# Mixture-of-experts encoder block: expert passes of 32 slots in four column groups, summed in PSUM

## The edit

- A pass has 32 slots in place of 64. The table of passes keeps its bound rule `E + SEQ * TOP_K // SLOTS - 1`, now 63.
- Gate and up are multiplied in one go: four matmuls of 32 stationary columns (gate left, gate right, up left, up right) go to four column groups of the array, into one PSUM bank. The down product puts even and odd rows of the contraction and both halves into four groups, and the spreading matmul sums over even and odd. The gather uses four groups of 256 columns.
- Gate and up share one eviction, one turn and one addition of the biases.
- The residual stream is put into four PSUM banks by matmuls with the identity, and every pass's spreading matmul and the down biases accumulate there; VectorE's additions to the stream are gone.
- The ring's size and the order of the transfers' issue stay; the units of gate and up now alternate.

The core of the diff (left out: names and places of buffers and constants, the arithmetic of the table of passes):

```diff
-SLOTS = 64
+SLOTS = 32
...
-SP_BANK = (7, 6, 3, 5)
+X_BANK, ROWS_BANK, TURNED_BANK, Y_BANK = 0, 1, 2, 3
+SUM_BANK = (4, 5, 6, 7)
...
-        banks = [ctx.enter_context(nc.psum_tensor(f"bank{i}", [P, 512], F32)) for i in range(8)]
+        banks = [ctx.enter_context(nc.psum_tensor(f"bank{i}", [P, 512], F32)) for i in range(4)]
+        sums = [ctx.enter_context(nc.psum_tensor(f"sums{c}", [P, 2 * 512], F32)) for c in range(TC)]
+        banks += [sums[c][:, n * 512:(n + 1) * 512] for c in range(TC) for n in range(2)]
...
-        w_by_unit = [(w, 2 * j) for w in (w_gate, w_up, w_down) for j in range(4)]
+        w_by_unit = [(w, 2 * j) for j in range(4) for w in (w_gate, w_up)] + [(w_down, 2 * j) for j in range(4)]
...
+            def rows_out(n):
+                act.wait_ge(gathered, n)
+                act.activation(xrow, banks[X_BANK][:, 0:256], ACT.Copy).then_inc(xrow_ready, 1)
+
             def one_pass(p, first):
-                act.wait_ge(unit_used[3], p + 1)
+                act.wait_ge(unit_used[7], p + 1)
                 if not first:
-                    act.wait_ge(gate_turned, p)
-                act.activation(grow, banks[1][:, :], ACT.Copy).then_inc(grow_ready, 1)
-                act.wait_ge(gate_clamped, p + 1)
-                act.activation(sg, g, ACT.Sigmoid, scale=ALPHA).then_inc(sig_ready, 1)
+                    act.wait_ge(gu_turned, p)
+                act.activation(gurow, banks[ROWS_BANK][:, :], ACT.Copy).then_inc(gurow_ready, 1)
                 if first:
                     act.wait_ge(biases_done, 1)
                     act.dma_start(bd, b_down[0].rearrange("e (j n) -> e j n", j=2)).then_inc(bd_in, 16)
                     act.wait_ge(biases_done, 2)
-                    act.activation(bias_p[:, 1, :, :].rearrange("p m q -> p (m q)"), banks[7][:, 0:FC * TABLE],
+                    act.activation(bias_of(1), banks[TURNED_BANK][:, :].rearrange("p (h m q) -> p h m q", h=2, q=TABLE),
                                    ACT.Copy).then_inc(biasu_ready, 1)
-                act.wait_ge(unit_used[7], p + 1)
-                act.activation(urow, banks[2][:, :], ACT.Copy).then_inc(urow_ready, 1)
                 act.wait_ge(G_turned, p + 1)
-                act.activation(GT, banks[6][:, 0:SEQ], ACT.Copy).then_inc(GT_ready, 1)
+                act.activation(GT, banks[Y_BANK][:, 0:SEQ], ACT.Copy).then_inc(GT_ready, 1)
+                act.wait_ge(gate_clamped, p + 1)
+                act.activation(sg, g_part, ACT.Sigmoid, scale=ALPHA).then_inc(sig_ready, 1)
                 rows_out(p + 2)
                 act.wait_ge(unit_used[UNITS - 1], p + 1)
-                act.activation(yrows, banks[3][:, :], ACT.Copy).then_inc(yrows_ready, 1)
-
-            def rows_out(n):
-                act.wait_ge(gathered, n)
-                act.activation(xrow, banks[0][:, :], ACT.Copy).then_inc(xrow_ready, 1)
+                act.activation(yrows, banks[Y_BANK][:, :], ACT.Copy).then_inc(yrows_ready, 1)
...
+            for c in range(TC):
+                for n in range(2):
+                    pe.matmul(banks[SUM_BANK[2 * c + n]], ident, acc[:, c, n * 512:(n + 1) * 512], start=True, stop=False,
+                              skip_group_check=True)
...
@@ -798,147 +815,135 @@
 
                 pe.wait_ge(S_ready, n)
                 for c in range(TC):
+                    for q in range(4):
+                        last = pe.matmul(banks[X_BANK][q * SLOTS:(q + 1) * SLOTS, 0:256], S[:, c, :],
+                                         xs[:, c, q * 256:(q + 1) * 256], start=(c == 0), stop=(c == TC - 1))
+                last.then_inc(gathered, 1)
+
+            def turn_x(n):
+
+                pe.wait_ge(xrow_ready, n)
+                for m in range(2):
+                    last = pe.transpose(banks[X_BANK][:, 256 + m * P:256 + (m + 1) * P], xrow[:, m * P:(m + 1) * P], ident)
+                last.then_inc(xrow_turned, 1)
+
+            def gates_and_ups(landed, odd):
+
+                for j in range(4):
+                    for u in (2 * j, 2 * j + 1):
+                        pe.wait_ge(unit_in[u], landed)
+                    for kk in range(2):
+                        k = 2 * j + kk
+                        x_k = xT[:, kk * P + j * SLOTS:kk * P + (j + 1) * SLOTS]
+                        for side in range(2):
+                            for half in range(2):
+                                at = kk * F + half * 512
+                                q = 2 * side + half
+                                last = pe.matmul(banks[ROWS_BANK][q * SLOTS:(q + 1) * SLOTS, :], x_k,
+                                                 unit(2 * j + side, odd)[:, at:at + 512],
+                                                 start=(k == 0), stop=(k == KC - 1))
+                            if kk == 1:
+                                last.then_inc(unit_used[2 * j + side], 1)
+
+            def downs(landed):
+
+                for j in range(4):
+                    u = 8 + j
+                    pe.wait_ge(unit_in[u], landed)
                     for half in range(2):
-                        last = pe.matmul(banks[0][half * SLOTS:(half + 1) * SLOTS, :], S[:, c, :],
-                                         xs[:, c, half * 512:(half + 1) * 512], start=(c == 0), stop=(c == TC - 1))
-                last.then_inc(gathered, 1)
-
-            def product(bank, src, units, landed, odd=False):
-
-
-                for u in units:
-                    pe.wait_ge(unit_in[u], landed)
-                    for kk in range(2):
-                        k = 2 * (u % 4) + kk
-                        for half in range(2):
+                        for kk in range(2):
+                            k = 2 * j + kk
+                            q = 2 * half + kk
                             at = kk * F + half * 512
-                            last = pe.matmul(banks[bank][half * SLOTS:(half + 1) * SLOTS, :], src(k),
-                                             unit(u, odd)[:, at:at + 512], start=(k == 0), stop=(k == KC - 1))
+                            last = pe.matmul(banks[Y_BANK][q * SLOTS:(q + 1) * SLOTS, :],
+                                             act_t[:, act_at(k):act_at(k) + SLOTS],
+                                             unit(u)[:, at:at + 512], start=(j == 0), stop=(j == 3))
                     last.then_inc(unit_used[u], 1)
 
-            def turn(bank, src, done):
-
-                for m in range(FC // 2):
-                    last = pe.transpose(banks[bank][:, m * P:(m + 1) * P], src[:, m * P:(m + 1) * P], ident)
-                last.then_inc(done, 1)
-
-            def turn_slots(p, first):
-
-                if not first:
-                    pe.wait_ge(added[1], p + 1)
+            def act_at(k):
+
+                return (k % 4) * 2 * SLOTS + (k // 4) * SLOTS
+
+            def turn_gu(p):
+
+                pe.wait_ge(gurow_ready, p + 1)
+                for m in range(4):
+                    last = pe.transpose(banks[TURNED_BANK][:, m * P:(m + 1) * P], gurow[:, m * P:(m + 1) * P], ident)
+                last.then_inc(gu_turned, 1)
+
+            def turn_gates(p):
+
                 pe.wait_ge(G_ready, p + 1)
                 for c in range(TC):
-                    last = pe.transpose(banks[6][:, c * P:(c + 1) * P], G[:, c, :], ident)
+                    last = pe.transpose(banks[Y_BANK][:, c * P:(c + 1) * P], G[:, c, :], ident)
                 last.then_inc(G_turned, 1)
 
-            def spread_results(p, tiles):
-
-
-                pe.wait_ge(GT_ready, p)
-                pe.wait_ge(yrows_ready, p)
-                pe.wait_ge(up_biased, p)
-                for i in tiles:
-                    c, n = i // 2, i % 2
-                    pe.wait_ge(added[i], p)
-                    half = slice(n * SLOTS, (n + 1) * SLOTS)
-                    pe.matmul(banks[SP_BANK[i]][:, :], GT[half, c * P:(c + 1) * P], yrows[half, :],
-                              start=True, stop=True).then_inc(spread[i], 1)
-
-            def biases(j, b, landed):
+            def spread(n, last=False):
+
+                pe.wait_ge(GT_ready, n)
+                pe.wait_ge(yrows_ready, n)
+                for c in range(TC):
+                    for half in range(2):
+                        rows = slice(half * 2 * SLOTS, (half + 1) * 2 * SLOTS)
+                        out_of = pe.matmul(banks[SUM_BANK[2 * c + half]], GT[rows, c * P:(c + 1) * P], yrows[rows, :],
+                                           start=False, stop=last, skip_group_check=True)
+                    if last:
+                        out_of.then_inc(sums_done, 1)
+
+            def biases(bank, b, landed):
 
                 pe.wait_ge(landed, 16)
                 for m in range(FC):
-                    last = pe.matmul(banks[3 if j == 0 else 7][:, m * TABLE:(m + 1) * TABLE],
+                    last = pe.matmul(banks[bank][:, m * TABLE:(m + 1) * TABLE],
                                      b[:, m * P:(m + 1) * P], oh[:, :], start=True, stop=True)
```

(223 more changed lines are left out.)

100 lines of the change are left out of this document (45 added, 55 removed).

## The computation

```python
def moe_ffn(h, w_router, b_router, w_gate, b_gate, w_up, b_up, w_down, b_down):
    logits = (h @ w_router + b_router)
    top_vals, top_idx = lax.top_k(logits, 4)
    gates = jax.nn.softmax(top_vals, axis=-1)
    # for each expert e and each token routed to it, xb = h[token]:
        g = jnp.minimum(xb @ w_gate[e] + b_gate[e], 7.0)
        u = jnp.clip(xb @ w_up[e] + b_up[e], -7.0, 7.0)
        act = (u + 1.0) * (g * jax.nn.sigmoid(1.702 * g))
        y[token] += (act @ w_down[e] + b_down[e]) * gate
x = x + y
return rms_norm(x, final_norm)
```

## Where the time went without the edit

| | |
|---|---|
| time, median of 3 runs | 1189.03 us (1187.29 to 1191.11) |
| span of the profiled execution | 1185.6 us |
| TensorE matmuls busy | 1137.8 us (96%) |
| VectorE busy | 342.1 us (29%) |
| ScalarE busy | 162.9 us (14%) |
| DMA, moved in the span | 420.62 MB, mean 355 GB/s |
| share of the chain that ended last | PE 78%, DMA queue's own 9%, VectorE 6%, DMA 4% |

### One profiled run, no edit

How to read it: one execution, slowest core, us unless ns; L and a number is a source line. 1 busy time by engine, 2 the same in 40 slices (tenths; PEclk the granted TensorE clock), 3 DMA queues, 4 the chain that set the end, 5 groups by cost and what they waited for, 6 DMA issues and landing times.

```text
span 1185.6 us, 14579 instructions
## 1 busy us (share of the span) xinstructions
PE 1137.8 (96%) x5079; PEld 428.8 (36%) x5080; DVE 342.1 (29%) x802; ACT 162.9 (14%) x326; POOL 14.8 (1%) x39
## 2 busy tenths in 40 slices
PE   7999969999999999999999998999999999999996
PEld 4556533333333333333333332333333333333332
DVE  3245431222233222322222223222222222222223
ACT  1123211111111111111111110111111111111111
POOL 1100000000000000000000000000000000000000
PEclk9999979999999999999999998999999999999998
DMA  9933149929999959999998998999999999999995
GB/s 326 406 153 142 62 175 386 410 86 402 410 410 409 409 205 399 410 409 410 410 410 325 345 410 337 401 410 410 409 409 410 410 409 409 410 410 410 410 409 208
DMA packets 113491, 420.62 MB, mean 355 GB/s; under 512 B 8008, under 2 KB 9184, under 8 KB 113472
## 3 DMA queue, kind: packets, MB, share of 16 engines
q1 hardware_dynamic: 111808, 419.73, 89.7%
q10 hardware_dynamic: 1664, 0.62, 0.2%
HBM read 419.28 MB, written 1.05 MB: 355 GB/s over the span
## 4 chain that ended last, share of the span: by engine, by line
PE 78%; SPq 9%; DVE 6%; DMA 4%; issue 2%; ACT 1%; DVEq 0%; POOL 0%; POOLq 0%; ACTq 0%
PE bank L815 53%; SPq L345 8%; PE bank L844 7%; PE bank L648 5%; PE bank L822 4%; DMA ring<-w_up 3%; PE bank L714 2%; DVE wout_a L1264 2%; DVE wout_a L1219 1%; PE bank L700 1%; DVE wout_a L1259 1%; PE bank L831 1%; DMA ring<-w_in 1%; PE bank L677 1%; PE bank L688 1%
## 5 line engine op out<-in xcount | busy, mean ns | idle before, releaser
L815 PE MATMUL bank<-ring,wout_a 128*64 128x512 f32 x3360 | 747.6, 597 | 15.7 <-DVE wout_a L1264 9.6
L815 PEld LDWEIGHTS bank<-ring,wout_a 128*64 128x64 f32 x3360 | 231.7, 137 | 499.7 <-issue 450.9
L1219 DVE TENSOR_TENSOR wout_a<-bank,qT_a 128x256 f32<-128x256 f32 x140 | 52.9, 419 | 582.9 <-PE bank L822 582.9
L844 PE MATMUL bank<-wout_a 64*128 64x512 f32 x280 | 107.5, 628 | 0.7 <-issue 0.7
L1229 DVE TENSOR_TENSOR acc<-bank,acc 128x512 f32<-128x512 f32 x140 | 89.5, 680 | 4.7 <-PE bank L844 4.7
L802 PE MATMUL bank<-xs,wout_a 128*64 128x512 f32 x288 | 71.5, 618 | 1.6 <-DVE wout_a L1195 1.6
L822 PE MATMUL bank<-cst,wout_a 128*128 128x128 f32 x424 | 67.7, 282 | 1.0 <-ACT wout_a L596 0.7
L822 PEld LDWEIGHTS bank<-cst,wout_a 128*128 128x128 f32 x424 | 46.1, 140 | 59.6 <-issue 56.7
L648 PE MATMUL bank<-ring 128*128 128x512 f32 (+1 forms) x160 | 64.9, 565 | 1.3 <-DMA ring<-w_in 1.3
L1209 DVE TENSOR_TENSOR wout_a<-bank,gains 128x512 f32<-128x512 f32 x36 | 24.9, 692 | 136.5 <-PE bank L822 136.5
L592 ACT ACTIVATE wout_a<-bank 128x512 f32<-128x512 f32 x35 | 20.9, 597 | 262.6 <-PE bank L815 262.6
(11 more groups left out here) (153 smaller groups left out, 361.8 us busy)
## 6 DMA issues: line engine op xcount, KB each, us to landing
ring<-w_down SPq DMA_DIRECT2D x128, 1024.0 KB, 13.4
ring<-w_gate SPq DMA_DIRECT2D x128, 1024.0 KB, 14.4
ring<-w_up SPq DMA_DIRECT2D x128, 1024.0 KB, 16.7
ring<-w_in SPq DMA_DIRECT2D x9, 1024.0 KB, 14.2
wout_a<-w_out SPq DMA_DIRECT2D x3, 1024.0 KB, 14.7
acc<-x SPq DMA_DIRECT2D x2, 512.0 KB, 3.9
ring<-w_out SPq DMA_DIRECT2D x1, 1024.0 KB, 17.1
out<-xs SPq DMA_DIRECT2D x2, 512.0 KB, 2.6
```

Source lines behind the costliest of these rows:

```text
L815: last = pe.matmul(banks[bank][half * SLOTS:(half + 1) * SLOTS, :], src(k), unit(u, odd)[:, at:at + 512], start=(k == 0), stop=(k == KC - 1))
L844: pe.matmul(banks[SP_BANK[i]][:, :], GT[half, c * P:(c + 1) * P], yrows[half, :], start=True, stop=True).then_inc(spread[i], 1)
L1219: last = dve.tensor_tensor(part(dst), part(banks[bank][:, :]), b, ALU.add)
```

## Forecast, written ahead of the run

The prediction took the weight stream, no longer TensorE, to bound the kernel (30.7 us per expert against 16.5 per pass). 1118 us without stops plus 117 us of stops gave 1235 us, range 1185 to 1295.

## Measured

Slower: a run takes 5.1% more time than it did.

The changed kernel takes 1250.15 us (median of 4 runs, 1249.57 to 1252.34), the kernel before 1190.02 us beside it: a ratio of 1.0509, 95% interval 1.0491 to 1.0527, so it is 5.1% slower.

What follows compares the result with a forecast made beforehand.

Steps and rivals of the forecast that it cites:

- The product is halved by four column groups side by side: Expert product on TensorE: 21.4 us per pass becomes about 10.5 if four column groups run side by side.
- A pass whose units lie in the ring takes 16.5 us: Expert stage: a resident pass takes 16.5 us, with a chain of VectorE and ScalarE steps exposed before the down product.
- If the stream never stopped, the time would be 1118 us: Weight stream: from 170 us, 933 us for about 365 units at 410 GB/s, then about 13 us: 1118 us.
- 48 passes, 12 experts with more than 32 tokens: Expert stage: with 32 slots, an estimated 12 experts exceed one pass, making 48 passes in all.
- A third pass stops the stream for its whole length: Weight stream: each pass of an expert beyond its second costs the stream its whole 16.5 us.
- A second pass stops it for 4.7 us: Weight stream: an expert's second pass costs about 4.7 us, to the first freed unit and the issue.
- The clock may fall while TensorE waits for units: TensorE: if its clock falls while waiting for units, passes and stops lengthen, towards 1300 us.
- The sum: Whole kernel: 1118 us without stops plus 117 us of stops (12 x 4.7 + 3.7 x 16.5) gives 1235 us.
- The strongest way to a faster kernel: Weight stream: fewer full experts or stops under 65 us in all would give about 1160 us; faster had chance 0.17.

## Afterwards

### Why the prediction was right, and which of its terms was mis-sized

The forecast was 1235 us, between 1185 and 1295, with slower by far the likeliest; 1250.15 us was measured against 1190.02 before, 5.1% slower (interval 4.9 to 5.3%).

**Main cause.** The weights of the experts (402.7 MB) come through a ring of 19 buffers of 1 MB at 410 GB/s, 30.7 us for each expert. Once an expert's last unit has landed, the ring is full with its 12 units and the next expert's first 7, and nothing can be loaded until the expert's last pass has used a unit. Halving the slots raised the passes from 35 to 48. The gaps in the weight packets rose from 46 to 118 us. The proof is in runs that leave out the tokens of further passes: with one pass for each expert the changed kernel took 1123.7 us with no gap at all; with at most two passes 1203.5 us; with all 1250.15 us. A second pass costs 6.1 us on average (79.8 us for 13), a third costs its full length, 15.6 us (46.7 us for 3).

**Where the gain of the halved product went.** Off the path. A pass's product fell from 21.4 us to 11.8 us on average and a pass whose units lie in the ring from 28.2 to 15.7 us, but with one pass for each expert the kernel before took 1129.7 us and the changed kernel 1123.7 us: 6 us apart for a product that is 282 us shorter, and between 400 and 900 us both moved 410 GB/s. 32 passes of 28.2 us are 902 us, already less than the stream's 933 us. TensorE set the time before only through its three further passes, which cost it 59.3 us; the changed kernel pays 126.5 us for its 16.

Point by point:

- *The product is halved by four column groups side by side.* Right. 32 MATMULs of the down product take 3.64 us where 16 took 3.65 us before. By the Trainium skill's "TensorEngine Tiling (Array Packing)", section "Theoretical Speedup", a small dimension of at most 32 gives a tiling factor of 4 and one of at most 64 a factor of 2; the trace agrees, twice as many MATMULs as with the two groups of before in the same time. The forecast took 10.5 us a pass; at the upper clock a pass's product takes 7.05 + 3.64 = 10.7 us, and the average was 11.8 us, as a part of it ran at the lower clock.
- *A pass whose units lie in the ring takes 16.5 us.* It took 15.7 us.
- *If the stream never stopped, the time would be 1118 us.* It was 1123.7 us with one pass for each expert. (The forecast's terms, 170 + 933 + 13 us, give a span of 1116; a run's time lies 2 us above its span, 1250.24 against 1248.4 us.)
- *48 passes, 12 experts with more than 32 tokens.* 48 passes, and 13 such experts: 16 passes beyond the first of an expert, 13 second and 3 third ones (45 passes remained with at most two for each).
- *A third pass stops the stream for its whole length.* Right: 15.6 us.
- *A second pass stops it for 4.7 us.* This term was mis-sized: the gaps are 5.8 to 7.7 us, and each such stop put the stream back by 6.6 to 8.0 us. (Held to two passes at most, the kernel gives 6.1 us for a second pass, as the last two of the 13 came when the stream no longer lost anything by them.) The forecast let the down product run along with its landing units, so that only the last unit's matmuls lay behind the last landing. In fact the down product starts at about the time when the last unit lands: the last unit lands 9.6 us after the last gates begin (318.2 and 308.6 us for one expert, 899.1 and 889.5 us for another), and the chain from there to the down product (last gates, spread, turn, biases, sigmoid) takes 8.8 to 10.0 us; the last gates are the last 16 MATMULs of gate and up. Of that, over 2 us are TensorE's clock behind a wait of 13 us: the granted clock was 0.50 (1.2 GHz, the lower of its two levels) over the last gates and 0.90 over the rest of the chain. Where that wait was filled with matmuls and nothing else was delayed, the clock stayed at 1.00 (2.4 GHz), the last gates took 1.9 us and not 3.6, the chain 7.1 us and not 9.4, and the gap was 4.7 us, the figure of the forecast, in three experts of three. With each spreading matmul done twice, the stop of 7.7 us even fell to 6.0 us, as the clock stayed at 1.00 there too.
- *The clock may fall while TensorE waits for units.* It did: 0.90 on average and 0.7 in many slices, 0.83 with one pass for each expert. By the Trainium skill's "TensorE: Matmul & The Clock Gate", section "Part 1: The HAM clock gate (the "warmup" mystery)", the lower clock is the default and activity releases it; the trace agrees, the clock is down behind waits of 12 to 13 us (the same 16 MATMULs of the last gates took 3.64 us there, and 1.92 us where the wait was filled). But it costs little here: the run at the mean clock of 0.83 (one pass for each expert) was the fastest of all. Filling only the waits behind an expert of one pass shortened ten stops by 12.4 us together but lost more where the fill ran without a wait (1265.4 us in all; 1314.3 us when every expert but the first was filled).
- *The sum.* The forecast's stops were 117 us, and those in the record are 118 us, but this match is partly luck: the short stops are longer (5.8 to 7.7 us for 4.7), and second passes stopped the stream in eleven experts where 12 were forecast, since two of the 13 fall in the row of five passes at the end, which follow one another without a wait. The floor and the gaps give 1123.7 + 118 = 1242 us. The other 8 us arise at the stops too, not at the end: behind the kernel with one pass for each expert the changed kernel is 128 us late after its last stop, at 974 us, and still 126 to 127 us late at the end. Each stop costs about 1 us more than its gap.
- *The strongest way to a faster kernel: fewer full experts or shorter stops, under 65 us in all, and about 1160 us.* It did not come: the data have 13 such experts and the stops cost 128 us. (The forecast's own sum gives 1183 us with 65 us of stops; 1160 us belongs to 42 us.)

That VectorE's additions to the stream went away (89.5 us busy) was worth nothing that shows: in the kernel before, no such addition is among the lines that the page gives for the chain that ended last. Neither the sum in PSUM nor the new order of the units was run by itself, so their own shares stay open, but with one pass for each expert the whole change gave 6 us, of which 1.3 us lie before the last weight packet lands and the rest behind it.

### What to carry to other kernels

Before a tile is made smaller to save engine time, add up the stream's floor (bytes over the measured rate) and compare it with the engine's time per tile: here 902 us against 933 us, so that only the passes beyond the first of each expert were worth anything, and halving the slots made more of exactly those. In a ring where only the last pass frees buffers, count what the ring holds when the last unit lands; if it is full, a second pass costs the way from the last landing to the first freed buffer and to the first new packet (here 5.8 to 7.7 us), and every further one its whole length (here 15.6 us). A fill that keeps TensorE's clock up pays only where the wait is certain.

### What the runs showed of the hardware

- Four groups of 32 columns, each with its own moving operand of 128x512 float32, run fully side by side: 64 MATMULs of gate and up took 7.05 us at the full clock, 0.11 us each, where two groups needed 0.22 us each (64 in 13.95 us); the stream beside them stayed at 410 GB/s (1175.6 to 1182.6 us of the changed kernel).
- The lower clock went with the faster run: one pass for each expert had a mean granted clock of 0.83, TensorE busy for 63% of the span, and took 1123.7 us; with matmuls put ahead of the wait for the last unit of up in every expert but the first, the clock was 0.986, TensorE busy for 92%, and it took 1314.3 us.
- A stop of the weight stream costs more than its gap without packets: gaps of 5.8 to 7.7 us put the stream back by 6.6 to 8.0 us, and gaps of 22.2 to 22.6 us by 23.0 to 24.3 us.
